# Written-out turns, earlier evacuations and a per-head length: a recurrence with matmul fill

**Profile.** One profiled execution on the slowest core, in us unless ns is written; L12 is line 12 of the kernel. 1 busy time (PEld: TensorE's weight loads), 2 busy tenths in 40 slices (PEclk: granted clock), 3 DMA queues, 4 the chain that ended last, 5 costly groups with the idle time before them and its releaser, 6 DMA issues. The chain is left out here.

```text
span 4564.3 us, 81346 instructions
## 1 busy us (share of the span) xinstructions
PE 3975.6 (87%) x33280; PEld 3628.9 (80%) x33280; DVE 1836.0 (40%) x3090; ACT 1302.7 (29%) x2162; POOL 310.3 (7%) x240
## 2 busy tenths in 40 slices
PE   6699888888888878874389699979999999999998
PEld 2499777777777777763366699979999999999997
DVE  2533323222223332333388533244453453443542
ACT  2311112222111221121056412143343343343432
POOL 1211111111111111111000000000000000000000
PEclk9899899999998989997599899989999999999999
DMA  6522211111111111100410433334334344343342
GB/s 215 175 70 70 67 52 42 42 40 42 42 44 47 40 46 46 42 23 10 145 42 18 132 124 101 103 111 126 111 116 129 111 119 132 107 141 111 108 129 75
DMA packets 558424, 393.15 MB, mean 86 GB/s; under 512 B 25072, under 2 KB 547976, under 8 KB 557072
## 3 DMA queue, kind: packets, MB, share of 16 engines
q1 hardware_dynamic: 510016, 328.80, 24.3%
q10 hardware_dynamic: 48080, 59.46, 3.7%
HBM read 306.86 MB, written 81.34 MB: 85 GB/s over the span
## 5 line engine op out<-in xcount | busy, mean ns | idle before, releaser
L540 PE MATMUL proj_ps<-h_hi,w_hi 128*128 128x416 f32 x1680 | 617.6, 368 | 115.9 <-ACT proj_out L552 101.3
L540 PE MATMUL proj_ps<-h_hi,w_lo 128*128 128x416 f32 x1680 | 609.7, 363 | 0.0
L540 PE MATMUL proj_ps<-h_lo,w_hi 128*128 128x416 f32 x1680 | 606.9, 361 | 0.0
L2057 DVE TENSOR_TENSOR ff_lo<-ff_raw,ff_hi 128x1024 fp32r<-128x1024 f32 x320 | 391.6, 1224 | 453.1 <-ACT ff_hi L2053 452.7
L1658 PE MATMUL ff_ps<-h_hi,ff_hi 128*128 128x416 f32 x1280 | 463.3, 362 | 25.1 <-DVE ff_lo L2057 23.9
L2053 ACT ACTIVATE ff_hi<-ff_raw 128x1024 fp32r<-128x1024 f32 x320 | 337.8, 1056 | 457.5 <-PE ff_ps L1658 430.9
L1658 PE MATMUL ff_ps<-hidden_hi,ff_hi 128*128 128x416 f32 x1280 | 460.8, 360 | 5.3 <-DVE ff_lo L2057 5.3
L1658 PE MATMUL ff_ps<-h_hi,ff_lo 128*128 128x416 f32 x1280 | 453.1, 354 | 0.0
L1658 PE MATMUL ff_ps<-hidden_hi,ff_lo 128*128 128x416 f32 x1280 | 453.0, 354 | 0.0
L1658 PE MATMUL ff_ps<-h_lo,ff_hi 128*128 128x416 f32 x1280 | 448.9, 351 | 0.0
L1658 PE MATMUL ff_ps<-hidden_lo,ff_hi 128*128 128x416 f32 x1280 | 448.4, 350 | 0.0
(11 more groups left out here) (284 smaller groups left out, 6046.9 us busy)
## 6 DMA issues: line engine op xcount, KB each, us to landing
ff_raw<-in_w_ff SPq DMA_DIRECT2D x320, 512.0 KB, 4.0
keep_proj<-proj_out ACTq DMA_DIRECT2D x140, 208.0 KB, 1.9
ada_w<-in_w_ada SPq DMA_DIRECT2D x24, 1024.0 KB, 5.8
w_raw<-in_w_in SPq DMA_DIRECT2D x42, 512.0 KB, 4.0
gates<-keep_proj SPq DMA_DIRECT2D x80, 208.0 KB, 2.5
keep_proj<-proj_out SPq DMA_DIRECT2D x70, 208.0 KB, 1.9
rows_mixed<-keep_proj SPq DMA_DIRECT2D x16, 896.0 KB, 6.0
x_then_x<-keep_xT SPq DMA_DIRECT2D x40, 208.0 KB, 2.4
```

The costliest lines, as they stand in the source:

```text
L540: mm = pe.matmul(self.ps[u][:, 0:BW], w[:, par, kk, :], a[:, kk, cols], start=(kk == 0 and j == 0), stop=(kk == KD - 1 and j == 2))
L2057: w.lo_s.done(dve.tensor_tensor(w.wlo[:, s % 2], w.raw[:, s % 4], w.whi[:, s % 2].bitcast(F32), ALU.subtract), s)
```

**Old kernel.**

| | us |
|---|---|
| median of 3 runs | 4560.56 |
| lowest, highest | 4556.97, 4565.95 |
| the profiled execution | 4565.98 |
| its span, first to last instruction | 4564.3 |
| PE busy | 3975.6 (87%) |
| DVE busy | 1836.0 (40%) |
| ACT busy | 1302.7 (29%) |
| POOL busy | 310.3 (7%) |

**Computes.**

```python
kk = heads(k * k_k)
kk = kk * rsqrt(maximum(sum(kk * kk, axis=-1, keepdims=True), 1e-24))   # length per token and head
k = k * (1 + (a - 1) * k_a)
S_t = S_{t-1} (diag(w_t) - kk_t^T (a_t * kk_t)) + v_t^T k_t ;  o_t = S_t r_t
mean = o.mean(-1); var = square(o - mean).mean(-1)                        # per token and head
o = (o - mean) * rsqrt(var + GN_EPS) * lnx_g + lnx_b
bonus = sum(r * k * r_k, axis=-1, keepdims=True) * v
y = (o + bonus) * g
```

**Patch.** It does five things. The turns 1 to 16 are written out one after another, without a loop, so that waits compare with constants; the `waited` increments on PE are gone. ScalarE evacuates single blocks at four more places (`take`), and does osq ahead of the rest of the evacuations. The length of kk is made per token and head: `ss` puts tokens on partitions and heads in 8 columns, DVE clamps these 128x8 numbers, POOL raises them to -0.5, and a new PE step `kn` spreads them back over the 64 channels of a head, with 30 fills ahead of it and 40 behind. ScalarE's square root, DVE's wide clamp and its reciprocal go. POOL multiplies r by r_k early (`rr`), so that only one product (`rk`) is left behind k2. DVE's order becomes k2, kkn, b, rho, kap, bh, kh.

```diff
+        k.head_of, k.knorm = k.m_gto[:, C:C + 2], k.m_lt8[:, C:C + NH]
+                for half, col, value in select_cols:
+                    step(pool.memset(k.head_of[half, col:col + 1], value))
...
-FILL_AT = {"g": 70, "bon": 45, "KtT": 8, ...
+FILL_AT = {"g": 30, "kn": 40, "bon": 45, "KtT": 8, ...
-    def waited(self, pe):
-        pe.sem_inc(self.pe_go, 1)
...
         op(dve.memset(self.W[:, :, 0:1], 1.0), "one")
+        p.wait(dve, "ss", turn)
+        op(dve.tensor_scalar(k.knorm[0:T, :], self.raw_bank[3][0:T, 0:NH], 1e-24, None, ALU.max), "ssm")
         p.wait(dve, "wa", turn)
...
-        a.wait(dve, "Wi", turn)
-        tt(split(self.KR[:, 1]), split(self.xs[:, 0:4, :]), self.Wnow, ALU.mult, "rho")
-        v.wait(dve, "k2", turn)
-        tt(self.KB[:, 0], self.t, self.Wi, ALU.mult, "kh")
-        a.wait(dve, "norm", turn)
-        op(dve.tensor_scalar(self.inv[:, :, :], self.inv[:, :, :], 1e-12, None, ALU.max), "ssm")
-        v.wait(dve, "ssm", turn)
-        op(dve.reciprocal(self.inv[:, :, :], self.inv[:, :, :]), "inv")
-        v.wait(dve, "inv", turn)
-        tt(self.kk[:, :, :], self.kk[:, :, :], self.inv[:, :, :], ALU.mult, "kkn")
+        p.wait(dve, "kn", turn)
+        tt(self.kk[:, :, :], self.kk[:, :, :], self.bank[3], ALU.mult, "kkn")
         v.wait(dve, "kkn", turn)
         tt(self.b, self.kk[:, :, :], av, ALU.mult, "b")
+        a.wait(dve, "W", turn)
+        tt(split(self.KR[:, 1]), split(self.xs[:, 0:4, :]), self.Wnow, ALU.mult, "rho")
...
+        a.wait(dve, "Wi", turn)
         op(dve.scalar_tensor_tensor(out=self.KB[:, 1], in0=self.b, scalar=-1.0, ...), "bh")
+        v.wait(dve, "k2", turn)
+        tt(self.KB[:, 0], self.t, self.Wi, ALU.mult, "kh")
...
+        def take(n):
+            while total - len(left) < min(n, total):
                 pj.evacuate(act, *left.pop(0))
                 if len(left) == NB and hi_left:
                     pj.make_hi(act, *hi_left.pop(0))
+        def projected(step):
+            take(filled_before(step) // BLOCK if step else total)
...
         f(self.z[:, :, :], self.z[:, :, :], ACT.Tanh, "tz", scale=0.5)
+        take(1)
         v.wait(act, ("scan", CH - 1), turn)
         f(self.Wnow, split(self.L), ACT.Exp, "W", scale=-KAPPA)
         f(self.Wi, self.L, ACT.Exp, "Wi", scale=KAPPA)
-        p.wait(act, "ss", turn)
-        act.wait_ge(self.y_stored, 16 * turn)
-        f(self.inv[:, :, :], self.bank[3], ACT.Sqrt, "norm")
         if hi_left:
             pj.make_hi(act, *hi_left.pop(0))
+        take(2)
         p.wait(act, "g", turn)
         v.wait(act, "b", turn)
         f(self.g, self.bank[2], ACT.Copy, "g")
+        take(3)
         p.wait(act, "V", turn)
-        v.wait(act, "bh", turn)
+        v.wait(act, "kh", turn)
         f(self.Vp, self.bank[5], ACT.Copy, "Vp")
+        take(4)
...
-        projected("OT")
         v.wait(act, "oc", turn)
         f(self.osq, self.oc[:, :, :], ACT.Square, "osq")
         projected(None)
...
+        p.wait(pool, ("R2", CH - 1), turn - 1)
+        v.wait(pool, "var", turn - 1)
+        tt(self.rk, self.xs[:, 0:4, :], self.cv("r_k", 4), ALU.mult, "rr")
+        v.wait(pool, "ssm", turn)
+        tt(k.knorm[0:T, :], k.knorm[0:T, :], k.half_power[0:T, 0:1].broadcast_to([T, NH]), ALU.pow, "kn")
+        g.wait(pool, "rr", turn)
         v.wait(pool, "k2", turn)
-        tt(self.rk, self.xs[:, 0:4, :], self.t, ALU.mult, "rk")
-        g.wait(pool, "rk", turn)
-        tt(self.rk, self.rk, self.cv("r_k", 4), ALU.mult, "rkk")
+        tt(self.rk, self.rk, self.t, ALU.mult, "rk")
...
-        self.waited(pe)
-        for h in HEADS:
-            mm = pe.matmul(self.bank[3][h], k.ones[h, :], self.sq[h], start=True, stop=True)
+        for j in range(NP):
+            mm = pe.matmul(self.raw_bank[3][0:T, 2 * j:2 * j + 2], self.sq[:, j, :], k.head_of, start=True, stop=True)
         done(mm, "ss")
...
-        g.wait(pe, "rkk", turn)
+        g.wait(pe, "kn", turn)
+        for j in range(NP):
+            for i, h in enumerate(HEADS):
+                scale = k.knorm[0:T, 2 * j + i:2 * j + i + 1].broadcast_to([T, HD])
+                mm = pe.matmul(self.bank[3][h, j, :], scale, k.ident[0:T, 0:T], start=True, stop=True)
+        done(mm, "kn")
+        g.wait(pe, "rk", turn)
         v.wait(pe, "oc", turn - 1)
-        self.waited(pe)
         for h in HEADS:
             mm = pe.matmul(self.bank[4][h], k.ones[h, :], self.rk[h], start=True, stop=True)
         done(mm, "bon")
...
         a.wait(pe, "g", turn)
-        self.waited(pe)
+        v.wait(pe, "kh", turn)
         grams(1, self.KB[:, 0], "gk")
...
         def each_turn(eng, body):
-            with eng.Fori(0, LOOPED // BODY) as i:
-                for par in range(BODY):
-                    body(BODY * i + par, par)
-            for c in range(LOOPED, NCH):
+            for c in range(NCH):
                 body(c, c % BODY)
```

More of the change, by code:

```diff
@@ L121, in build_constants @@
         crows = ctx.enter_context(nc.sbuf_tensor("c_rows", [NCROW, P], F32))
-        k.ones, k.last, k.stat = k.pair[:, 0:C], k.m_le[:, C:C + 2 * RT].rearrange("p (r w) -> p r w", w=2), k.m_lt[:, C:C + 4 * NP * CH // 2]
+        k.ones, k.last, k.stat = k.pair[:, 0:C], k.m_le[:, C:C + 2 * RT].rearrange("p (r w) -> p r w", w=2), k.m_lt[:, C:C + 2 * NP * CH]
+        k.head_of, k.knorm = k.m_gto[:, C:C + 2], k.m_lt8[:, C:C + NH]
         pair = ctx.enter_context(nc.sbuf_tensor("pair_halves", [P, P], F32))
@@ L658 @@
 DVE_FRONT = ["sg"]
-DVE_STEPS = ["one", "z0", "z1", "sig"] + per_chunk("scan") + ["t1", "t2", "k2", "rho", "kh", "ssm", "inv", "kkn", "b", "kap", "bh", "bv",
+DVE_STEPS = ["one", "ssm", "z0", "z1", "sig"] + per_chunk("scan") + ["t1", "t2", "k2", "kkn", "b", "rho", "kap", "bh", "kh", "bv",
              "Nd", "Mb", "Ld", "Lk", "Mk", "Lo", "L2", "X2", "X3", "y", "Y2", "Q2", "Q3"] + per_chunk("Sa", "S") + [
              "sum", "mean", "oc", "var", "varm", "on", "yg", "yb", "yv", "yr"]
-ACT_STEPS = ["tz", "W", "Wi", "norm", "g", "Vp", "Kt", "N2", "Bt", "L4", "yt", "Y2T", "Y4T"] + per_chunk("RH", "R2", "SA") + ["osq"]
-POOL_STEPS = ["rk", "rkk", "X1", "Q1", "rstd"]
-PE_STEPS = ["ss", "V", "wa", "g", "bon", "gb", "gl", "gk", "KtT", "N2", "L2", "BtT", "X2", "L4", "X3", "y", "yt",
+ACT_STEPS = ["tz", "W", "Wi", "g", "Vp", "Kt", "N2", "Bt", "L4", "yt", "Y2T", "Y4T"] + per_chunk("RH", "R2", "SA") + ["osq"]
+POOL_STEPS = ["rr", "kn", "rk", "X1", "Q1", "rstd"]
+PE_STEPS = ["ss", "V", "wa", "g", "kn", "bon", "gb", "gl", "gk", "KtT", "N2", "L2", "BtT", "X2", "L4", "X3", "y", "yt",
             "Y2T", "Y2", "Q2", "Y4T", "Q3"] + per_chunk("RH", "R2", "SA", "O", "S") + ["OT"]
-FILL_AT = {"g": 70, "bon": 45, "KtT": 8, "BtT": 8, "L4": 7, "X3": 8, "yt": 7, "Y2": 7, "Y4T": 7,
+FILL_AT = {"g": 30, "kn": 40, "bon": 45, "KtT": 8, "BtT": 8, "L4": 7, "X3": 8, "yt": 7, "Y2": 7, "Y4T": 7,
            ("RH", 0): 3, ("R2", 0): 3, ("SA", 0): 4, ("S", 0): 3, ("RH", 1): 4, ("R2", 1): 4, ("SA", 1): 4, ("S", 1): 48}
@@ L719, in __init__ @@
         self.y_stored = ctx.enter_context(nc.semaphore("yr_stored"))
-        self.pe_go = ctx.enter_context(nc.semaphore("pe_waited"))
         self.dve_s = Steps(ctx, nc, "wkv_dve", DVE_STEPS)
@@ L884, in vector_turn @@
         oc = split(self.oc[:, :, :])
+        dve.wait_ge(self.y_stored, 16 * turn)
         tt(oc, o, bc(self.stat[:, 0, :], C), ALU.subtract, "oc")
@@ L910, in f @@
             a.done(act.activation(out, x, func, **kw), name)
-        def projected(step):
-            before = filled_before(step) if step else total * BLOCK
-            while left and (total - len(left) + 1) * BLOCK <= before:
+        def take(n):
+            while total - len(left) < min(n, total):
                 pj.evacuate(act, *left.pop(0))
@@ L1148, in build_rwkv @@
     BODY = 2 // PER
-    LOOPED = (FILLED - 1) // BODY * BODY
     with ExitStack() as ctx:
@@ L1174, in each_turn @@
         def each_turn(eng, body):
-            with eng.Fori(0, LOOPED // BODY) as i:
-                for par in range(BODY):
-                    body(BODY * i + par, par)
-            for c in range(LOOPED, NCH):
+            for c in range(NCH):
                 body(c, c % BODY)
         def tiles(c, par):
-            if isinstance(c, int) and c >= FILLED:
+            if c >= FILLED:
                 return []
@@ L1188, in next_tiles @@
         def next_tiles(c, par):
-            if isinstance(c, int) and c >= FILLED - 1:
+            if c >= FILLED - 1:
                 return tiles(c, par)[1:]
@@ L1194, in ahead @@
         def ahead(c):
-            return not isinstance(c, int) or c + 1 < NCH
+            return c + 1 < NCH
         with nc.Block() as block:
@@ L1205, in body @@
                     if ahead(c):
-                        w.sync_rows(sp, c + 2, ds((c + 1) * T, T))
-                    w.sync_store(sp, c + 1, ds(c * T, T))
+                        w.sync_rows(sp, c + 2, slice((c + 1) * T, (c + 2) * T))
```

(1 more changed line is left out.)

10 lines of the change are left out of this document (1 added, 9 removed).

**Estimate beforehand.** It took PE's waits for evacuations, `on` and loop boundaries, plus clock lost behind stops, as the bound: 101.3 + 74.3 + 23.2 + 74.9 - 24 - 7 + 17.1 = 259.8 off 4560.56 gives 4301 us; range 4257 to 4343.

**Outcome.** New time over old: 0.938, so faster.

| | before | after |
|---|---|---|
| median of 4 runs | 4563.26 | 4281.57 |
| lowest, highest | 4556.97, 4567.00 | 4272.85, 4287.98 |
| the profiled execution | 4565.98 | 4287.98 |
| its span | 4564.3 | 4286.3 |
| store of the 17th turn's output | 2215.58 | 1941.27 |

The ratio is 0.938, with a 95% interval of 0.936 to 0.940. The forecast was 4301, so the change brought 282 us (278.0 between the profiled executions) where the sum said 259.8. Of the 278.0, 274.3 are there by the store of the 17th turn (2215.58 - 1941.27), with which the recurrence ends.

What follows compares the result with a forecast made beforehand.

Steps and rivals of the forecast that it cites:

- The likeliest case: Whole kernel: all the summed gains and costs hold, giving 4301 us; chance 0.70.
- (A): Filled turns: PE's fill waits 14 times for ScalarE's evacuation of proj_ps; evacuating earlier gains 101.3 us.
- (B): End of filled turns: transposition OT waits for DVE's `on`; osq ahead of the last evacuations gains 74.3 us.
- (C): Loop boundaries: `ss` waits behind OT at 12 of them; writing the turns out gains 23.2 us.
- (D): Filled turns: OT, V, ss and mid-fill matmuls run at a lowered clock behind stops; 5.35 us a turn, 74.9 gained.
- kn: New PE step in filled turns: taken at 1.7 us each, costing 24 us over 14 turns, bounds 15 to 34.
- Instruction fetch: Written-out filled turns: PE's "issue" stops cost 0.5 us a turn, 7 us in all, bounds 0 and 9.
- The last three turns: Turns 15 to 17, without fill: DVE's shorter chain lets gb follow 5.7 us earlier; gain 17.1, bounds 12 to 20.
- R2: Filled turns: short stops still break the denser turn, the clock doesn't come back, 4376 us; chance 0.06.
- R1: Filled turns: small new wait at osq, block 7's evacuation or kn, 1 to 3 us each, 4315 to 4343; chance 0.13.
- R3: Mid-turn on ScalarE: the load make_hi needs holds evacuations, so waits for proj_ps and cold fill remain, 4439 us; chance 0.05.
- R4: Written-out turns: code starves PE's sequencer, fetch stops at 2.5 us each make it slower, 4586 us; chance 0.03.

Runs made afterwards that it cites:

- Take alone: The kernel before with only the four earlier evacuations on ScalarE added: 4423.09 us, ratio 0.969.
- written out alone: The kernel before with only turns 1 to 16 written out, the increments kept: 4536.56 us, ratio 0.994.
- the spread kernel: The changed kernel with the fill's 28 strips over 16 turns, two in each of turns 1 to 12, one in 13 to 16: 4242.12 us, ratio 0.930.
- osq alone: The kernel before with only osq moved ahead of the last evacuations: 4477.56 us, ratio 0.981.
- after with the loop: The changed kernel with turns 1 to 13 as a loop again and the increments behind PE's waits put back: 4362.00 us, ratio 0.955.
- after without kk: The changed kernel with the length of kk made the old way (square root, wide clamp, reciprocal; no step kn): 4290.85 us, ratio 0.940.
- with the increments: The changed kernel with an increment behind each of PE's waits put back, 23 a turn: 4293.97 us, ratio 0.941.

**Why the prediction was right, and where it was off.**

**The total.** The likeliest case came about, 19 us better than its middle and inside the range. Up to the store of turn 14 the kernel is 1998.31 - 1745.62 = 252.7 us earlier, where the terms of the filled turns made 242.7. Turns 15 to 17 gave 21.6 and not 17.1, and the stages behind 3.7, for which there was no term; other builds of this kernel differ there by more (last section), so that share is luck. That is 10.0 + 4.5 + 3.7 = 18.2, the whole difference.

**(A) and (B)** stood as put: both waits are gone from the filled turns, and so is the cold fill. Take alone met its price.

**(C)** was right for the kernel before (28 against 23.2), and the size of a boundary was read from the right rows. That the same loop would cost 65 to 68 us in the changed kernel wasn't seen; it didn't matter for the sum, since the change removes both.

**(D)** The clock is 1.00 over the filled turns from the third on (0.98 and 0.99 in the first two). The price missed one step: wa, behind V, was cold too in before, 1.44 us at 961.53 and 2.02 at 1066.13 against 1.16. That is 0.3 to 0.9 a turn.

**kn** was mis-sized. It takes 1.09 us in a filled turn, like transpositions side by side, below the 1.7 taken and at the short bound of 1.1: 14 x 0.6 = 8.5 us. **Instruction fetch** stopped PE nowhere in after's filled turns, so the 7 us were too much. It wasn't imagined: written out alone has three such stops, up to 1.1, and the spread kernel one, 0.71. These three make 1.4 to 2.0 us a filled turn; the 14 filled turns came out 10.0 / 14 = 0.7 a turn better than their terms, so 0.7 to 1.3 us a turn in the other direction stay unassigned.

**The last three turns.** Turn 15 gained 6.0 us (68.29 to 62.25). gb starts 7.4 us earlier behind the store of turn 14 (18.81 in before, 11.45 in after): 5.8 by the chain, as forecast, and 1.5 because ss and V ahead of it are warm, which the sum had put under the filled turns. The clock takes 1.3 of it back (R2). gb starts 3.8 us behind the end of k2, where the forecast had it, but not for its reason: it had bon end last and bh after 3.2 us. Here bh ends last, after 3.8, since b takes 1.33 us, with POOL's rk beside it (1753.39 to 1754.66), and 0.69 in the filled turns. Turn 17 gained 11.8 (from its load to its store 64.23 to 52.43): of which 5.3 by the time that gb starts (24.53 us behind the load in before, 19.21 in after), the chain as forecast. The rest is clock, for which there was no term: RH and the products behind it took 0.46 us for four matmuls in before and 0.28 in after, and the mean clock of that stretch was 0.63 and then 0.76. The other 3.8 lie between turn 15 and that load.

**The rivals.** R1: the slack at OT is 1.8 us and no new wait came. R2, the clock not coming back, didn't happen in the filled turns: short stops as ss's 0.89 don't cost the clock there. In turn 15 of after, which has no fill, it did happen for 3.3 us:

```profile
1780.00:1784.00 4.00, 2.55 (x74) 2.14 (x70) 0.82 (x2) 1.15 (x3) 0.00 (x0) 1.00 0.02 4
1784.00:1787.30 3.30, 3.30 (x62) 3.30 (x64) 0.00 (x0) 0.00 (x0) 0.00 (x0) 0.50 0.00 0
```

The clock falls to half although PE had stood idle for 0.8 us at most at a time since 1771, and in before the same products ran at 1.00. So the stretch at 1.00 that the prediction set against R2 speaks for that stretch only. R3: take alone leaves no wait for proj_out. R4: the fetch queue moves 250 packets in all (270 in before), and PE doesn't stop for it in the filled turns. On the branch, the Trainium skill's "Advanced Engine Details and Errata", section Control Flow Timing, would have made the loop worth about a microsecond, by an estimate from its figures for a branch; the measurement, 28 alone and 65 to 68 in the changed kernel, decides against it here.

**What the sum hid.** The parts alone gave 139 + 85 + 36 + 28 = 288 us, and the whole 282. That they add up is an accident of two errors of opposite sign: take and kk remove the same stop, so that kk adds nothing once take is there, and early osq raises the price of the loop, so that the two together should be worth more than 85 + 28 (no run has these two alone). By the stores of the 17th turn, in single executions, they add up less well: 139.4 + 93.8 + 41.1 + 30.4 = 304.7 against 274.3. Taken out of the changed kernel the same parts are worth 67 (take), 148 (osq), 68 (the loop) and about nothing (kk).

**What to carry to other kernels.**

Price a part twice, in the kernel as it is and in the kernel as the other parts leave it: a stop that two parts cure is to be counted once, and a stop that sits ahead of another may be hiding a part of its price. Where a stop costs clock, add up every small step behind it until a row shows full speed again (here five, 4.3 us a stop), not only the step that waits. Look at a part in each kind of turn by itself: kk costs in the turns with fill what it gives in those without. When the dense turns have become dense, look for turns in which PE idles and move dense work there: that brought 39 us more.

**What the runs showed that was not expected.**

The price of the loop's boundary depends on what PE did ahead of it. Behind an OT that had waited over 5 us, ss stood 2.5 to 3.1 us (before); behind an OT that hadn't waited, 3.1 to 4.1 (osq alone, after with the loop); written out, 0.83 to 0.89 in both cases. That PE's sequencer uses the stop to run ahead through the jump would fit this, but it is only argued.

The stages behind the recurrence, the same in every kernel, took from 2343.3 us (written out alone) to 2354.4 (after without kk) by the profiled executions, from the store of the 17th turn to the end of the span: 2345.0 in after, 2352.0 with the increments, 2353.7 with the loop. In after without kk 5.8 us of it are four "issue" stops of PE in the MLP, where after has one of 0.5; for the others the cause is open. So differences under some 10 us between two builds of this kernel are to be read at the end of the stage that was edited, not from the total.
